# Causal attention of a two-block model: the second gate chunk of a head pair in two parts, on either side of the third step's scores and the second step's transposes

**Profile.** One profiled execution on the slowest core, in us unless ns is written; L12 is line 12 of the kernel. 1 busy time (PEld: TensorE's weight loads), 2 busy tenths in 40 slices (PEclk: granted clock), 3 DMA queues, 4 the chain that ended last, 5 costly groups with the idle time before them and its releaser, 6 DMA issues.

```text
span 2152.5 us, 27204 instructions
## 1 busy us (share of the span) xinstructions
PE 1992.6 (93%) x9276; PEld 1649.2 (77%) x9276; DVE 1169.0 (54%) x2121; ACT 747.2 (35%) x1091; POOL 1054.1 (49%) x1301
## 2 busy tenths in 40 slices
PE   6889799889788999799999999989997999999997
PEld 5678677678677888687878888778886878888886
DVE  7885657875666554745433233665547454232325
ACT  3333434324423444423323223234444223232231
POOL 5524246333253444555555555634445565555553
PEclk9999899899999999899999999999998999999998
DMA  4112122112121212222222222212122222222221
GB/s 164 65 65 83 46 77 93 54 68 78 50 78 59 79 59 79 80 96 97 83 101 98 97 97 97 94 63 79 59 79 78 97 89 88 100 96 97 97 97 59
DMA packets 28030, 178.58 MB, mean 83 GB/s; under 512 B 3872, under 2 KB 4000, under 8 KB 7456
## 3 DMA queue, kind: packets, MB, share of 16 engines
q1 hardware_dynamic: 24192, 169.88, 22.6%
q10 hardware_dynamic: 3744, 7.45, 1.0%
HBM read 175.22 MB, written 2.10 MB: 82 GB/s over the span
## 4 chain that ended last, share of the span: by engine, by line
issue 42%; POOL 34%; PE 22%; DVE 1%; POOLq 0%; ACT 0%; DVEq 0%; ACTq 0%
POOL W_lo L445 34%; PE bank L459 22%; DVE X L1921 0%; POOLq L440 0%; PE bank L512 0%; PE bank L505 0%; POOLq L442 0%; POOL SPARES L436 0%; DVE L L2181 0%; ACT MRG_hi L1012 0%; DVE MRG_lo L1459 0%; DVE PRE L2223 0%; DVE TMP L1482 0%; DVE PRE L2191 0%; ACT PR L1363 0%
## 5 line engine op out<-in xcount | busy, mean ns | idle before, releaser
L445 POOL TENSOR_TENSOR W_lo<-W_raw,W_hi 128x256 fp32r<-128x256 f32 x1280 | 1052.2, 858 | 1066.8 <-ACT W_hi L1007 1066.8
L459 PE MATMUL bank<-H_hi,W_hi 128*128 128x512 f32 x1272 | 510.9, 402 | 20.1 <-POOL W_lo L445 17.5
L459 PE MATMUL bank<-H_lo,W_hi 128*128 128x512 f32 x1272 | 501.5, 394 | 0.0
L459 PE MATMUL bank<-H_hi,W_lo 128*128 128x512 f32 x1272 | 500.9, 394 | 0.0
L1007 ACT ACTIVATE W_hi<-W_raw 128x2048 fp32r<-128x2048 f32 x160 | 305.3, 1908 | 331.8 <-PE bank L459 299.9
L459 PE MATMUL bank<-Y_hi,W_hi 128*128 128x512 f32 x956 | 382.4, 400 | 17.4 <-ACT PR L1363 10.0
L459 PE MATMUL bank<-Y_lo,W_hi 128*128 128x512 f32 x956 | 377.5, 395 | 0.0
L459 PE MATMUL bank<-Y_hi,W_lo 128*128 128x512 f32 x956 | 376.9, 394 | 0.0
L459 PEld LDWEIGHTS bank<-H_hi,W_hi 128*128 128x128 f32 x1272 | 243.7, 192 | 76.8 <-POOL W_lo L445 21.7
L459 PEld LDWEIGHTS bank<-H_hi,W_lo 128*128 128x128 f32 x1272 | 242.5, 191 | 52.3
L459 PEld LDWEIGHTS bank<-H_lo,W_hi 128*128 128x128 f32 x1272 | 243.4, 191 | 47.9
(11 more groups left out here) (300 smaller groups left out, 2413.3 us busy)
## 6 DMA issues: line engine op xcount, KB each, us to landing
W_raw<-in_stream SPq DMA_DIRECT2D x160, 1024.0 KB, 4.8
BT<-in_bias ACTq DMA_DIRECT2D x8, 320.0 KB, 3.2
X<-in_x ACTq DMA_DIRECT2D x4, 512.0 KB, 10.1
out<-X SPq DMA_DIRECT2D x8, 256.0 KB, 2.2
BT<-in_rope ACTq DMA_DIRECT2D x2, 512.0 KB, 3.5
MC<-in_causal ACTq DMA_DIRECT2D x2, 256.0 KB, 3.6
MS<-in_window ACTq DMA_DIRECT2D x1, 321.0 KB, 11.2
NM<-in_columns ACTq DMA_DIRECT2D x1, 320.0 KB, 11.4
```

The source lines that it names most:

```text
L445: ins = nc.gpsimd.tensor_tensor(W[1][:, s, part], W_raw[:, s, part], W[0][:, s, part].bitcast(F32), ALU.subtract)
L459: mm = pe.matmul(out, lhs[a], rhs[b], start=(not begun and k == 0 and a == 0 and b == 0), stop=(not more and k == n - 1 and a == 1), skip_ ...
```

**Timings so far.**

| what | before |
|---|---|
| time, median of 3 runs | 2155.24 us (2153.87 to 2156.73) |
| span of the profiled execution | 2152.5 us |
| TensorE matmul busy | 1992.6 us, 93% |
| VectorE busy | 1169.0 us, 54% |
| GpSimd busy | 1054.1 us, 49% |
| ScalarE busy | 747.2 us, 35% |
| mean granted TensorE clock | 0.965 |

**Reference program.**

```python
proj = rms_norm(x, g_mix[l]) @ w_in[l]
u_pool, q_lat, kv_lat, u_lru, gate_logit = jnp.split(proj, [...], axis=-1)
q = (rms_norm(q_lat, g_q) @ w_q_up)          # 8 heads, 64 plain + 32 rotary columns
kv = (rms_norm(c_kv, g_kv) @ w_kv_up)        # 8 heads, 64 keys + 64 values
s = jnp.einsum('bqhd,bkhd->bhqk', q_blk, k) * scale        # query blocks of 128
p = jax.nn.softmax(jnp.where(k_pos[None, :] <= q_pos[:, None], s, -jnp.inf), axis=-1)
y_mla = jnp.einsum('bhqk,bkhd->bqhd', p, v) @ w_mla_o[l]
gates = jax.nn.sigmoid(gate_logit + b_gate[l]).reshape(B, S, 3, D)
merged = gates[:, :, 0] * y_pool + gates[:, :, 1] * y_mla + gates[:, :, 2] * y_lru
x = x + merged @ w_out[l]
```

**Patch.** In a pair's second step (s = 1) the gate chunk is no longer issued whole behind the transposes. Four of its eight slices of the contraction, 12 matmuls, are issued ahead of the scores of the third step, together with the wait for the bank `G[1]`; the other four slices stay where the chunk was, behind the transposes of the second step. They add into the same bank, and the chunk's completion is signalled by the last one, as before. The first, third and fourth chunks stay as they are.

```diff
                     for s in range(4):
                         a, half = divmod(s, 2)
+                        gk = uk + 1 + s // 2
+                        ahead = 4 if s == 1 else 0
+                        if ahead:
+                            bank(b2.free, f"q{jj}1")
+                            second = chunk_pairs(gk % 2, 1, H)
+                            three(pe, G[1][:, :], second[:ahead], more=True)
                         if s < 3:
                             scores(s + 1)
                         bank(b2.pn, f"{jj}{s}")
...
                         pe_transposes(pe, b2_reach(s)).then_inc(b2.tr.sem, 1)
 
-                        gk = uk + 1 + s // 2
                         if s == 2:
                             pe.wait_ge(w_lo, unit(2, l, gk) + 6 * j + 3)
-                        if s == 1:
-                            bank(b2.free, f"q{jj}1")
-                        elif s > 1:
+                        if s > 1:
                             bank(b2.free, f"g{jj}{s - 2}")
                         if s == 0:
                             three(pe, G[0][:, :], first[5:], begun=True).then_inc(b2.done.sem, 1)
+                        elif ahead:
+                            three(pe, G[1][:, :], second[ahead:], begun=True).then_inc(b2.done.sem, 1)
                         else:
                             three(pe, G[s % 2][:, :], chunk_pairs(gk % 2, s % 2, H)).then_inc(b2.done.sem, 1)
                         bank(b2.lo, f"pt{jj}{s}" + ("b" if half else "a"))
```

**Estimate beforehand.** TensorE was taken to set the pace in the causal attention, fed by the small engines. Eight pairs keeping about 1.25 us each gave 10 us gained, so 2145.2 us was predicted, with a range of 2139.5 to 2150.5.

**After the run.** Run time went down by 1.0%.

The changed kernel takes 2134.44 us (median of 4 runs, 2131.92 to 2136.14), against 2155.98 us for the kernel before in the same comparison: 21.5 us less, ratio 0.9899 with a 95% interval of 0.9885 to 0.9912. That is twice the gain forecast, and outside the range.

The account below looks back on a forecast made before the run.

Parts of the forecast that it names:

- two waits of 0.85 and 0.94 us a pair: TensorE idles before the third step's scores and before the second step's transposes, together about 1.8 us a pair.
- Half of the chunk is longer than either wait: In each pair's second step, 12 of 24 gate matmuls, some 2.7 us, move to the first wait, filling both.
- the second attend comes about 2 us earlier: In each pair, with both waits filled, the second step's attend was to come about 2 us earlier.
- The weights for the third chunk: GpSimd was to end these weights at 703.7 us, just ahead of the third gate chunk's new start at about 704.5 us.
- A pair keeps about 1.25 us: Gain left at each pair's fourth step: its probabilities coming 0.7 to 0.8 us earlier, with the slack of 0.54 us.
- the fourth step's probabilities come only 0.7 to 0.8 us earlier: These hang on row maxima behind ScalarE's gate tanh, which hardly moves, so they were estimated to gain only this much.
- the slack of 0.54 us: In the fourth step, time between the normalised probabilities' end at 712.17 us and the transposes' start at 712.71 us.
- There are eight pairs: 8 x 1.25 = 10 us: Total gain over all eight head pairs of the attention, with the rest of the program moving up whole.
- The way to slower: Second step's transposes 0.6 us later, delay running through the softmax chain unrecovered: eight pairs cost 5 us, 2160 us; slower: 0.03.

Follow-up runs that it names:

- three kernels' traces: Kernel before with useless matmuls in first gap alone, 2148.64 us, or second alone, 2148.43 us; changed kernel with moved slices behind third step's scores, 2141.03 us.

**Why the prediction was wrong: the filled waits were seen, the clock behind them was not.**

The 21.5 us have two causes. The larger is waits taken out of TensorE's path: the moved half of the gate chunk saves 1.60 us in each of eight head pairs, 12.8 us (from a pair's first transposes to its fourth step's 19.73 or 19.74 us in every pair, against 21.33 or 21.34 us in every pair of the kernel before with useless matmuls in its two gaps, where the clock does not fall). The smaller is the one that the forecast left out: before, TensorE stood idle twice in short succession, and behind that its granted clock fell to the lower level in six of the eight pairs. This cost 9.3 us by the trace, and 8.2 to 8.5 us when it was measured alone; after the change the clock no longer falls there. The sum, 21.0 to 22.1 us, holds the measured 21.5; as each measured gain is uncertain by some 3 us, the agreement is no closer than that.

- **TensorE is the engine to relieve, and two waits of 0.85 and 0.94 us a pair stand in its way: right.** The first is gone after; of the second 0.23 us are left, moved to the fourth step.
- **Half of the chunk is longer than either wait, so both are filled, and the second attend comes about 2 us earlier: right.** It comes 10.06 us behind the pair's first transposes, where it came 12.26 us behind them, 2.2 us earlier. The weights for the third chunk did not stop it: they were ready at 705.30 us, and the chunk began at 706.12 us.
- **A pair keeps about 1.25 us, since the fourth step's probabilities come only 0.7 to 0.8 us earlier: the mechanism was right, the size too small.** ScalarE's gate tanh did not move (13.42 us behind the first transposes before, 13.43 us after), and the fourth step now waits for its probabilities. But these come 1.13 us earlier: they end 712.17 - 691.37 = 20.80 us behind the first transposes before, and 712.63 - 692.96 = 19.67 us after. They hang on ScalarE's high part of the third step's transposed probabilities. It waited for the transposes before (15.42 us behind the first ones); now it follows directly on ScalarE's work behind the tanh, at 14.32 us, 1.10 us earlier. Of the slack of 0.54 us, 0.07 us remain between the end of the probabilities and the start of the transposes, so that the pair keeps 1.13 + 0.54 - 0.07 = 1.60 us: 12.8 us for eight pairs, not 10.
- **"There are eight pairs: 8 x 1.25 = 10 us": this is the step that failed, for it took one pair as the price of all and left the clock out.** The timeline that was read was that of the first pair, where the clock stays up. In six others the granted clock falls to the lower level behind the two waits: 0.53 to 0.58 in the 3.6 us that follow, and in the second pair seven transposes in 1.68 us where the first pair has 0.98. The sum lacked that term, 8.2 to 8.5 us. With 1.60 us a pair instead of 1.25 alone it would have given 2155.24 - 12.8 = 2142.4 us; the other 8 us are the clock.
- **That the clock is a cause, and does not only go along with the gain, was shown by filling the gaps of the kernel before with useless matmuls, without moving a step.** With four such matmuls in each of the two gaps the kernel took 2148.34 us, in the first alone 2148.64 us, in the second alone 2148.43 us, against 2156.88 us. Which gap was filled made no difference: in these traces the fall needs both.
- **The way to slower, a delay of the transposes that runs through the softmax: the delay came, the loss did not.** The transposes of the second step come 0.57 us later after the first step's than before, but the gate tanh, which they might have pushed, stays where it was.

The Trainium skill, page "TensorE: Matmul & The Clock Gate", section "A second HAM failure mode: psum-queue depth-cycling", tells of a kernel in which short idle times between groups of matmuls, coming often enough, let the clock swing between its two levels, and the throughput is lost in falling and rising again. This trace agrees in six of eight pairs: 0.85 and 0.94 us of idle time, 1 us of work between them, and a granted clock of 0.53 to 0.58 in the 3.6 us behind them.

What stays open: why the first pair of each layer, with the same two waits, kept its clock (8.93 and 8.91 us between its second and third transposes) in the profiled run. No run varied this. Six falls are those of the one execution that was profiled; the mean granted clock of ten timed executions of the kernel before lies between 0.961 and 0.966, that of the changed kernel in four between 0.968 and 0.970, and how many pairs fell in each is not known. Nor do the runs tell whether the succession of two waits matters or only their sum, 1.79 us: filling either gap takes away both.

**What to carry to other kernels.**

Two short waits of TensorE close behind each other can cost more than their own length, as here: read the granted clock of the microseconds that follow them, and compare the same instruction's duration across all repetitions before one of them is taken as the price of all. To learn what the clock alone costs, put matmuls of no use into the gap, short enough that nothing behind them moves: here 8.5 us came back from added work. A filled wait is worth its own length, less what a later wait takes back (here 1.79 us of waits gave 1.60 us), plus what the clock had lost behind it.

**What the runs showed of the hardware that had not been expected.**

Two waits of TensorE of 0.85 and 0.94 us, with about 1 us of work between them, were followed in six of eight pairs by a granted clock of 0.53 to 0.58 in the next 3.6 us, at 1.4 to 1.7 us lost each time. One such wait alone was not, in any of the eight pairs of three kernels' traces. Four 128x512 matmuls, about 1.1 us in the trace, in either gap kept the clock at 1.00.
